# HGRN2's level products in seven visits of TensorE a head group, multiplied up by GpSimd level by level

### What does this kernel compute?

```python
proj = h @ lw["w_in"]
...
q = jax.nn.silu(hq).reshape(bt, length, HGRN_HEADS, HGRN_KDIM)
log_f = jnp.logaddexp(jnp.log(lb3), jnp.log1p(-lb3) + jax.nn.log_sigmoid(u))
k = -jnp.expm1(log_f)
...
b = jnp.cumsum(log_f..., axis=2)
decay = jnp.exp(jnp.where(causal, b[:, :, :, None] - b[:, :, None, :], -jnp.inf))
attn = jnp.einsum("bcihk,bcijhk,bcjhk->bcijh", qc, decay, kc)
o_intra = jnp.einsum("bcijh,bcjhv->bcihv", attn, vc)
```

### What was edited?

The 24 steps of a group are no longer issued two at the end of a slot. A table (`BURSTS`) places whole levels at counts of weight tiles of the projection (8 tiles a slot), between two of them where the count falls inside a unit: levels 0 and 1 after tile 16, level 2 after 31, 3 after 45, 4 after 58, 5 after 70, 6 after 82, 7 after 92. A third buffer for the gathered keys lies in a part of `hs_f`. GpSimd walks through the levels without reference to slots. VectorE joins the decays in slots 2, 3 (three levels in one go) and 6, where it had been slots 2, 4, 5 and 6; ScalarE's gathers and VectorE's merges go to slots by tables of their own.

```diff
-JOINS = {2: (1, 2), 4: (2, 3), 5: (3, 5), 6: (5, 8)}
+JOINS = {2: (1, 2), 3: (2, 5), 6: (5, 8)}
...
-def steps_in(slot):
-    return [i for i in (2 * slot, 2 * slot + 1) if 0 <= i < NSTEP]
+BURSTS = {16: (0, 1), 31: (2,), 45: (3,), 58: (4,), 70: (5,), 82: (6,), 92: (7,)}
+KA_EARLY = {1: [(1, 0), (1, 1), (1, 2)], 2: [(2, 0)], 3: [(2, 1), (2, 2)], 4: [(3, 0), (3, 1)], 5: [(3, 2)],
+            6: [(4, 1), (4, 2)], 7: [(5, 0)], 8: [(5, 2)]}
+KA_LATE = {5: [(4, 0)], 7: [(5, 1)]}
+UPS = [(lv, b) for lv in range(1, LEVELS + 1) for b in ((0, 2, 1) if lv == LEVELS else range(NB))]
+MERGES = {2: (0, 1), 4: (2,), 5: (3,), 7: (4,), 9: (5,)}
+KEEPS = {10: [(6, 2)], 12: [(7, 1), (7, 2)]}
...
         ka = [sb("ka", [P, BW], F32, hgrn_scope), ktok[3]]
         hs_f = sb("hs_f", [P, NC - 1, P], F32, hgrn_scope)
+        ka.append(hs_f[:, 3:6, :].rearrange("p c n -> p (c n)"))
...
+    def raised(eng, g, lv, b):
+
+        eng.wait_ge(up_ready.sem, up_ready.at(g, UPS.index((lv, b)) + 1))
...
             for k in range(KT):
+                if between is not None and k > 0:
+                    levels_at(g, KT * between + k)
                 for j, (w, h) in enumerate(((w_hi, h_hi), (w_hi, h_lo), (w_lo, h_hi))):
...
+        def levels_at(g, at):
+
+            for lv in BURSTS.get(at, ()):
+                for b in range(NB):
+                    level_step(g, lv, b)
...
+        def level_step(g, lv, b):
+            i = step(lv, b)
+            if lv == 0:
+                pe.wait_ge(q_ready, g * 3 + 1)
+            elif lv <= IN_BLOCK:
+                pe.wait_ge(ka_ready.sem, ka_ready.at(g, i - NB + 1))
+            else:
+                raised(pe, g, lv - 1, b)
...
         def hgrn(g, k):
-            for i in steps_in(k):
...
+            levels_at(g, KT * (k + 1))
             for i in turns_in(k):
...
-                project(g, 6 + k // NB, k % NB, b_tile(k)[1])
+                project(g, 6 + k // NB, k % NB, b_tile(k)[1], between=k)
                 if k == 0:
                     turn_v(g, 2)
                 hgrn(g, k)
...
# ScalarE, at the start of a slot (KA_EARLY) or ahead of emptying its unit (KA_LATE)
+        def gather_keys(g, lv, b):
+
+            if lv == 1:
+                act.wait_ge(q_ready, g * 3 + 3)
+            else:
+                raised(act, g, lv - 1, b)
+            s = 1 << (lv - 1)
+            act.activation(ka[b][:, :].rearrange("p (n two s) -> p n two s", two=2, s=s),
+                           pairs(0, 3, s, b * BW, BW), ACT.Copy).then_inc(ka_ready.sem, 1)
...
# VectorE
-            if k == 4:
-                wait(up_ready, g, NB)
+            if k == 3:
+                raised(dve, g, 1, NB - 1)
...
# GpSimd
-        def hgrn(g, k):
-            for i in steps_in(k):
-                lv, b = level(i)
-                if lv == 0:
-                    continue
+        def hgrn(g):
+            for lv, b in UPS:
+                wait(lv_ready, g, step(lv, b) + 1)
+                if lv == 1:
+                    pool.wait_ge(q_ready, g * 3 + 3)
+                else:
+                    raised(pool, g, lv - 1, b)
+                if lv in (2, 3, 6):
+                    wait(decay_ok, g, {2: 1, 3: 2, 6: 3}[lv])
                 s = 1 << (lv - 1)
                 n = BW // (2 * s)
-                wait(lv_ready, g, i + 1)
...
                 for upper in (0, 1):
...
                     ins = pool.tensor_tensor(v, v, w.broadcast_to([P, 2, n, s]), ALU.mult)
                 ins.then_inc(up_ready.sem, 1)
```

More of the change, by code:

```diff
@@ L63 @@
 Y_FIRST = 10
-ACT_ROUND, DVE_ROUND, DT_ACT, DT_DVE = 10, 99, 6, 16
-def level(i):
-    return i // NB, i % NB
-def steps_in(slot):
-    return [i for i in (2 * slot, 2 * slot + 1) if 0 <= i < NSTEP]
+ACT_ROUND, DVE_ROUND, DT_ACT, DT_DVE = 10, 100, 6, 16
+BURSTS = {16: (0, 1), 31: (2,), 45: (3,), 58: (4,), 70: (5,), 82: (6,), 92: (7,)}
[5 more added lines that the diff above has]
+KEEPS = {10: [(6, 2)], 12: [(7, 1), (7, 2)]}
 def turns_in(slot):
@@ L691, in mixers @@
     rstd_ok, y_final, y_stored, so_stored = sem("rstd_ok"), sem("y_final"), sem("y_stored"), sem("so_stored")
-    hs_loaded, decay_ok = sem("hs_loaded"), Count(sem("decay_ok"), 4)
-    up_ready = Count(sem("up_ready"), LEVELS * NB)
+    hs_loaded, decay_ok = sem("hs_loaded"), Count(sem("decay_ok"), 3)
+    up_ready = Count(sem("up_ready"), len(UPS))
     ka_ready = Count(sem("ka_ready"), IN_BLOCK * NB)
@@ L703, in mixers, with step @@
     hrstd_ok, o_final, o_stored, soh_stored = sem("hrstd_ok"), sem("o_final"), sem("o_stored"), sem("soh_stored")
+    def step(lv, b):
+        return lv * NB + b
+    def raised(eng, g, lv, b):
+        eng.wait_ge(up_ready.sem, up_ready.at(g, UPS.index((lv, b)) + 1))
     def parts_at(k):
@@ L877, in _, with project @@
     def _(pe):
-        def project(g, t, b, hb, cols_n=P):
+        def project(g, t, b, hb, cols_n=P, between=None):
             i, _, n = tile(g, t)
@@ new lines, in levels_at @@
+        def levels_at(g, at):
[10 more added lines that the diff above has]
+                raised(pe, g, lv - 1, b)
+            if b == 0:
+                if lv == 1 or lv == 4:
+                    pe.wait_ge(ms_read, g * NB + (2 if lv == 1 else 3))
+                elif lv == 3 or lv == 5:
+                    pe.wait_ge(v_kept, g * NB + (2 if lv == 3 else 3))
+                elif lv > IN_BLOCK:
+                    pe.wait_ge(lv_merged.sem, lv_merged.at(g, 1 if lv == 6 else 5))
+            for j in range(CB):
+                c = b * CB + j
+                s = 1 << (lv - 1) if lv else 0
+                w = max(BS, s)
+                for t in range(P // w):
+                    rows = slice(w * t, w * (t + 1))
+                    out = lv_out(lv, b)[rows, j * w:(j + 1) * w]
+                    own = slice(c * P + w * t, c * P + w * (t + 1))
+                    other = slice(c * P + w * (t ^ 1), c * P + w * ((t ^ 1) + 1))
+                    if lv == 0:
+                        last = pe.matmul(out, k_sum[:, own], q_t[:, own], start=True, stop=True)
+                    elif lv <= IN_BLOCK:
+                        last = pe.matmul(out.rearrange("p (n two s) -> p n two s", two=2, s=s),
+                                         ka[b][:, j * P + w * t:j * P + w * (t + 1)],
+                                         pairs(1, 2, s, c * P + w * t, w), start=True, stop=True)
+                    else:
+                        last = pe.matmul(out, (kf_t, kb_t)[t % 2][:, own], (qf_t, qb_t)[t % 2][:, other],
+                                         start=True, stop=True)
+            last.then_inc(lv_ready.sem, 1)
@@ L1037, in hgrn @@
                 if i == 0:
-                    pe.wait_ge(up_ready.sem, up_ready.at(g, LEVELS * NB))
+                    pe.wait_ge(lv_ready.sem, lv_ready.at(g, NSTEP))
+                if i < 3:
+                    raised(pe, g, LEVELS, b)
                 if i < 3:
@@ L1153, in _ @@
         for k in range(8 * NB):
-            project(g, 6 + k // NB, k % NB, k % NB)
+            project(g, 6 + k // NB, k % NB, k % NB, between=k)
             if k == 0:
@@ L1303, in ssd_rstd, with hgrn_late @@
             act.activation(rstd, rstd, ACT.Exp, scale=-0.5).then_inc(rstd_ok, 1)
+        def gather_keys(g, lv, b):
[6 more added lines that the diff above has]
+                           pairs(0, 3, s, b * BW, BW), ACT.Copy).then_inc(ka_ready.sem, 1)
+        def hgrn_late(g, k):
+            for lv, b in KA_LATE.get(k, ()):
+                gather_keys(g, lv, b)
         def hgrn(g, k):
@@ L1311, in hgrn @@
                                   ).then_inc(hs_loaded, 16)
-            for i in steps_in(k):
-                lv, b = level(i)
-                if lv == 0 or lv > IN_BLOCK:
-                    continue
[L1316 to L1327, removed]
-                wait(lv_ready, g, i + 1)
+            for lv, b in KA_EARLY.get(k, ()):
+                gather_keys(g, lv, b)
+            for lv, b in KEEPS.get(k, ()):
+                wait(lv_ready, g, step(lv, b) + 1)
                 w = 1 << (lv - 1)
@@ L1460, in stage_b @@
                     conv_tanh(g, k - 1)
+                hgrn_late(g, k)
                 if k == 12:
@@ L1706, in hgrn @@
         def hgrn(g, k):
[L1707 to L1711, removed]
+            for lv in MERGES.get(k, ()):
+                wait(lv_ready, g, step(lv, NB - 1) + 1)
                 out = at_in[:, :].rearrange("p (c i) -> p c i", i=BS)
@@ L1729, in hgrn @@
                         dve.tensor_copy(at_chunks[rows, :, BS * t:BS * (t + 1)], out[rows])
-            if k in JOINS and k <= 4:
+            if k in JOINS and k < 6:
                 join_decays(g, k)
@@ L1736, in hgrn @@
                     dve.wait_ge(hs_loaded, g * 32 + 32)
-                    wait(decay_ok, g, 4)
+                    wait(decay_ok, g, 3)
                 cs = range(b * CB, (b + 1) * CB)
@@ L1882, in _ @@
                 b_evac(g, k)
-                if k in JOINS and k > 4:
+                if k in JOINS and k > 5:
```

(6 more changed lines are left out.)

### What did one profiled run look like?

The page is one execution under the profiler, slowest core; times in us unless marked ns, Lnnn a source line. Parts: engine busy times, 40 slices in busy tenths (PEclk is TensorE's granted clock), DMA queues, the critical chain, the costliest instruction groups (busy, mean ns, idle before and its releaser), DMA issues.

```text
span 3003.2 us, 57464 instructions
## 1 busy us (share of the span) xinstructions
PE 2973.4 (99%) x22229; PEld 2827.8 (94%) x22229; DVE 1750.2 (58%) x3007; ACT 1353.1 (45%) x2651; POOL 941.2 (31%) x1086
## 2 busy tenths in 40 slices
PE   7999999999999999999999999999999999999999
PEld 5899999999999999999999999999999999998887
DVE  4746857668578476575684624344378455455554
ACT  6445456455564555555645533212253232234443
POOL 0024435346245353462453430000114343440110
PEclk9999999999999999999999999999999999999999
DMA  7723122122122231221222325443312322227653
GB/s 264 263 66 101 53 79 79 49 79 79 49 83 73 64 100 39 86 77 51 74 82 67 118 69 171 139 129 92 117 38 61 87 65 80 73 66 248 201 184 103
DMA packets 294016, 300.29 MB, mean 100 GB/s; under 512 B 13240, under 2 KB 254768, under 8 KB 293808
## 3 DMA queue, kind: packets, MB, share of 16 engines
q1 hardware_dynamic: 247968, 230.17, 24.7%
q10 hardware_dynamic: 45840, 67.27, 7.1%
HBM read 247.93 MB, written 49.46 MB: 99 GB/s over the span
## 4 chain that ended last, share of the span: by engine, by line
PE 97%; DMA 0%; DVE 0%; ACT 0%; POOL 0%; issue 0%; SPq 0%; ACTq 0%; DVEq 0%; POOLq 0%
PE bank L892 44%; PE bank L2448 15%; PE bank L2486 15%; PE bank L2497 9%; PE bank L950 1%; PE bank L1028 1%; PE bank L962 1%; PE bank L1057 1%; PE bank L963 1%; PE bank L964 1%; PE bank L928 1%; PE bank L1032 1%; PE bank L1066 1%; PE bank L899 1%; PE bank L935 1%; PE bank L1090 0%
## 5 line engine op out<-in xcount | busy, mean ns | idle before, releaser
L892 PE MATMUL bank<-h_hi,w_hi 128*128 128x384 f32 x2496 | 863.5, 346 | 0.0
L892 PE MATMUL bank<-h_hi,w_lo 128*128 128x384 f32 x2496 | 835.8, 335 | 0.0
L892 PE MATMUL bank<-h_lo,w_hi 128*128 128x384 f32 x2496 | 835.0, 335 | 0.0
L892 PEld LDWEIGHTS bank<-h_hi,w_hi 128*128 128x128 f32 x2496 | 468.9, 188 | 12.7 <-issue 7.3
L892 PEld LDWEIGHTS bank<-h_lo,w_hi 128*128 128x128 f32 x2496 | 469.4, 188 | 0.6
L892 PEld LDWEIGHTS bank<-h_hi,w_lo 128*128 128x128 f32 x2496 | 468.5, 188 | 0.0
L2036 POOL TENSOR_TENSOR kq<-kq,fg 128x384 f32<-128x384 f32 x288 | 291.0, 1039 | 161.5 <-PE bank L1028 130.5
L1565 DVE SCALAR_TENSOR_TENSOR acc<-bank,taps,acc 128x372 f32<-128x372 f32 (+5 forms) x512 | 249.0, 507 | 68.1 <-ACT acc L1192 56.7
L1280 ACT ACTIVATE cumb<-cumb,tok_g 128x128 f32<-128x128 f32 x576 | 176.0, 389 | 71.8 <-POOL cumb L1997 71.8
L1533 DVE TENSOR_TENSOR w_lo<-raw,w_hi 128x1024 fp32r<-128x1024 f32 x104 | 140.4, 1350 | 38.3 <-ACT w_hi L1173 38.3
L2448 PE MATMUL bank<-a_hi,v_hi 128*128 128x384 f32 x480 | 160.8, 335 | 0.6 <-DVEq L3253 0.6
(11 more groups left out here) (389 smaller groups left out, 6892.0 us busy)
## 6 DMA issues: line engine op xcount, KB each, us to landing
raw<-in_w_in SPq DMA_DIRECT2D x104, 512.0 KB, 4.1
raw<-in_ffn_w SPq DMA_DIRECT2D x78, 512.0 KB, 5.7
cumb<-cum_scratch SPq DMA_DIRECT2D x72, 512.0 KB, 6.0
ada_late<-in_ada_w SPq DMA_DIRECT2D x8, 2048.0 KB, 9.3
raw_d<-in_ffn_w SPq DMA_DIRECT2D x32, 512.0 KB, 5.0
small<-gate_scratch ACTq DMA_DIRECT2D x72, 192.0 KB, 2.4
hid_scratch<-small SPq DMA_DIRECT2D x20, 576.0 KB, 3.6
s_sum<-hid_scratch ACTq DMA_DIRECT2D x53, 192.0 KB, 3.6
```

The lines of the kernel that those rows point to most:

```text
L892: last = pe.matmul(out, w[i][:, k, :], h[:, k, blk(hb)], start=(k == 0 and j == 0), stop=(k == KT - 1 and j == 2))
```

### How long did it take before?

| what | value |
|---|---|
| time, median of 3 runs (lowest, highest) | 3002.67 us (3002.37, 3002.84) |
| the profiled execution: its own time / its span | 3004.96 us / 3003.2 us |
| busy TensorE, VectorE, ScalarE, GpSimd | 99%, 58%, 45%, 31% of the span |
| TensorE's granted clock, mean | 0.998 |
| chain of work that ended last | TensorE 97%, every other engine 0% |
| largest lines of that chain | 892 (input projection) 44%; 2448 15%; 2486 15%; 2497 9% |
| small products of levels 0 to 7 (lines 1026, 1028, 1032) | busy 78.3 us in all |
| TensorE waiting for GpSimd, or for line 1322's gathers | not in the list of its waits |
| 1098.1 to 1157.4 us of one group: busy TensorE, VectorE, ScalarE, GpSimd | 59.30, 48.90, 27.38, 43.90 us |
| one gather of keys by ScalarE (line 1322) in that stretch | 0.51 to 0.71 us |

### What did the forecast say?

The prediction took TensorE to bound the kernel where the change acts. From 3002.7 us it subtracted 10.9 us for fewer visits and added 2 us given back, forecasting about 2993.5 us, range 2988 to 3001.

### What happened to the run time?

Run time stayed within half a per cent, up by 0.15%.

The changed kernel takes 3008.09 us (median of 17 runs, 3005.55 to 3011.24), the kernel before 3004.33 us in the same comparison (17 runs, 3002.31 to 3004.63): a ratio of 1.0015, with a 95% interval of 1.0009 to 1.0022. It is slower by 3.8 us.

What follows compares the result with a forecast made beforehand.

Steps and rivals of the forecast that it cites:

- a case to which the prediction gave 0.18: Whole kernel: the changed kernel's time lies within 0.2% of the kernel before; chance 0.18.
- What bounds the kernel: Where the change acts: TensorE, 99% busy, bounds; only its own slot cost can shrink, and the danger is a new wait.
- The saving: TensorE's visits to small products: eight in place of twelve a group, four of 0.34 us in 8 groups, 10.9 us.
- Whether GpSimd keeps pace: GpSimd's multiplications between visits: level 1's 8.2 us and a 0.6 us gather just fit about 9 us; later levels fit.
- what is given back: New TensorE waits: 0.15 us a group and a little more for projection banks emptied late, 2 us in all.
- The strongest way to the other side: GpSimd, slowed by VectorE's joins and taps, 0.5 us late at six visits: 24 us, giving 3016 us; slower had 0.12.

### Why was the prediction wrong?

**The cause of the measured outcome.** 2993.5 us was predicted (2988 to 3001), and 3008.1 us measured, 3.8 us and a ratio of 1.0015 above the kernel before, a case to which the prediction gave 0.18. The change makes GpSimd multiply in unbroken blocks of 5 to 8 us, and VectorE's joins of decays fall inside them. The joins, the same seven instructions a group, grow from 34.0 to 58.7 us summed over the eight groups, about 3 us a group. From the first convolution on VectorE has next to no spare time, so it empties the projection banks late, and TensorE waits 2.1 us in each of the seven groups with convolutions: 15 us. Another 2 us go to waits for gathers. The fewer visits save about 13 us, so some 4 us are lost, as measured. Shown by runs: with only the last three joins moved ahead of slot 6's convolution, into a pause of GpSimd, they took 0.64 in place of 2.37 us, and the kernel 3000.6 us against 3005.6 before the change; with half of GpSimd's multiplications left out it took 2994.5 us, 11.1 us below. The last three joins account for 1.2 of the 2.1 us a group. How the rest divides between the early joins and VectorE's other work beside GpSimd is not shown.

**What bounds the kernel: right before, incomplete after.** The prediction said that TensorE bounds it and that the danger is a new wait. Both held, but it looked for the wait in the wrong place.

**The saving: the price right, the count wrong.** It put the price of going to the small products and back at 0.34 us, and counted four visits fewer in each of 8 groups, 10.9 us, on the ground that slot 0's visit stays. The trace shows five fewer: slot 0's transposes stay, but without small products behind them they no longer cost that price. With half of GpSimd's multiplications left out, TensorE's stretch from the values' transposes to the keys', in a group with convolutions, takes 58.90 us in place of 60.14, 1.24 us less, and TensorE still waits 0.37 us there for banks with the restart, so five visits are worth about 1.6 us a group. In the last group, which has no convolution to empty, 1.39 us came of it, since a wait of 0.27 us for a gather at level 1 is in it; that this is also 4 x 0.35 is luck. The Trainium skill, "TensorEngine Tiling (Array Packing)", section "Key Properties", says that a change of the tiling mode drains TensorE. The trace agrees in so far as going from 128x128 weights to 128x32 ones and back costs 0.34 us beyond the products; it does not show how much of that is a drain.

**Whether GpSimd keeps pace: nearly right.** It summed 8.2 us of multiplications and a 0.6 us gather into the 9 us up to level 2's third block, and found that they just fit. Level 1 took 8.38 us, and TensorE waited 0.25 us for that block's gather in each of the seven groups, where the prediction allowed 0.15. The later levels fitted.

**The step that failed: what is given back, 2 us in all, of which some 0.8 us for projection banks that are emptied late.** The banks cost 15 us. Two things were not read. The first is VectorE's spare time: it was known only as a mean, 48.9 busy of 59.3 us, which looks roomy but includes the slots ahead of the first convolution. The profile's windows for the kernel before, from the first convolution on (columns: us, then busy time of TensorE, weight loads, VectorE, ScalarE, GpSimd, with instructions; then granted clock, DMA share, GB/s):

```profile
1111.85:1149.00 37.15, 37.15 (x507) 35.05 (x507) 35.74 (x62) 16.85 (x31) 30.88 (x31) 1.00 0.14 37
```

VectorE is busy 35.74 of 37.15 us, 96%: it was nearly as full as TensorE. The second is what the new order of GpSimd does to VectorE. The prediction asked whether joins hold up GpSimd, and took the later levels to have no join beside them. The last three joins, in slot 6, do stand inside level 4's block, and there it is the joins that are held up: 2.37 us in place of 0.63. Their place accounts for 1.2 of the 2.1 us a group (60.88 against 59.66 us for the same stretch). 0.26 us ahead of slot 11 stays even with half of GpSimd's multiplications, and was not followed up.

**The strongest way to the other side: right engines, wrong direction.** It had GpSimd slowed by VectorE and TensorE waiting for GpSimd by 0.5 us at each of six visits, 3016 us. Of that, 0.25 us at one visit came true. In the main it was VectorE that was slowed by GpSimd.

**The early joins were not where most was lost.** These are the joins of levels 2 to 4, done in one go in slot 3 ahead of the first convolution. With the joins put back into four places, but the levels still visited in bursts, the kernel took 3020.1 us, 14.5 above the one before: three joins ahead of the first convolution partly hide in time in which VectorE waits for GpSimd anyway. With the joins alone moved, and the visits left as before, the same place costs 5.9 us (3011.5 us), since level 1 is done later there and the joins run beside level 2. With the change and the last joins moved, holding GpSimd until the early joins are done shortened two of them from 2.22 to 0.80 us, but the kernel took 3002.6 us against 3005.4, a smaller gain than without the hold, because TensorE then waits 0.83 us a group for a gather of level 3.

### What carries over to other kernels?

Before shortening the engine that bounds a stretch, read the busy share of every engine that empties its buffers over just that stretch, and not over the loop: here an engine at 96% behind the bottleneck gave the saving back. When GpSimd's work is gathered into blocks, look up which VectorE instructions with two SBUF inputs fall inside them and move those into GpSimd's pauses; here one move of three short instructions was worth 8.7 us (from 3.8 above the kernel before to 5.0 below it). Measure a wait of TensorE by the distance of matmul starts and not by its listed idle time, which showed a third of it here.

### What did the runs show of the hardware?

The same VectorE operation with two inputs in SBUF took three times as long beside GpSimd's multiplications as in a pause. Two of the joins by form in the kernel before (line, form, count, total us and mean ns):

```profile
L1697 DVE TENSOR_TENSOR fg<-fg 128x72 f32<-128x72 f32 x8 | 1.9, 234 | 0.0
L1697 DVE TENSOR_TENSOR hdec<-fg 128x18 f32<-128x18 f32 x8 | 2.1, 259 | 0.3
```

and in the changed kernel:

```profile
L1720 DVE TENSOR_TENSOR fg<-fg 128x72 f32<-128x72 f32 x8 | 6.5, 809 | 0.0
L1720 DVE TENSOR_TENSOR hdec<-fg 128x18 f32<-128x18 f32 x8 | 6.3, 786 | 0.3
```

Some 0.8 us whether 72 or 18 columns, close to one GpSimd multiplication of 0.84 us (5.06 us for six); in GpSimd's pause the join of 18 columns takes 0.18 us. It looks as if each waits out one GpSimd instruction. The Trainium skill, "SBUF — State Buffer", section "Summary: rules for kernel authors", says that when a VectorE instruction has two SBUF inputs while a GpSimd instruction reads SBUF, the later one blocks until the other is done; these rows agree. The taps, which read the projection bank from PSUM, take 2.53 us inside a GpSimd block (1112.87 us in the changed kernel) and as long after GpSimd's last one, in the kernel before:

```profile
1156.74 2.54 DVE L1565 SCALAR_TENSOR_TENSOR acc<-bank,taps,acc 128x372 f32<-128x372 f32 x4 [0.77 <-ACT acc L1192]
```
